# Second weight chunk of each sub-layer: its lo part made on GpSimd, and two of its products moved ahead of the gate sums

**Profiler page.** One profiled execution on the slowest core, in us unless ns is written; L12 is line 12 of the kernel. 1 busy time (PEld: TensorE's weight loads), 2 busy tenths in 40 slices (PEclk: granted clock), 3 DMA queues, 4 the chain that ended last, 5 costly groups with the idle time before them and its releaser, 6 DMA issues.

```text
span 1508.4 us, 20567 instructions
## 1 busy us (share of the span) xinstructions
PE 1482.3 (98%) x8011; PEld 1264.7 (84%) x8011; DVE 1168.1 (77%) x1399; ACT 803.9 (53%) x996; POOL 165.5 (11%) x96
## 2 busy tenths in 40 slices
PE   7999999999999999999999999999999999999998
PEld 5688888997978887888878888799988888888886
DVE  6888777867899878788687887766878988776563
ACT  4544455566473456555465564654746545555553
POOL 0000003213311110000000000040324011000000
PEclk9999999999999999999999999999999999999999
DMA  9899866555677847788667887555566777566652
GB/s 348 287 315 309 329 222 195 168 159 188 213 241 246 278 169 230 258 277 285 234 220 256 275 276 248 173 181 164 163 204 226 246 265 240 170 185 190 188 190 98
DMA packets 203877, 343.46 MB, mean 228 GB/s; under 512 B 18546, under 2 KB 118130, under 8 KB 203780
## 3 DMA queue, kind: packets, MB, share of 16 engines
q1 hardware_dynamic: 185636, 276.08, 56.1%
q10 hardware_dynamic: 18144, 66.07, 12.8%
HBM read 341.05 MB, written 1.05 MB: 227 GB/s over the span
## 4 chain that ended last, share of the span: by engine, by line
PE 87%; DVE 8%; ACT 2%; issue 2%; DMA 0%; POOL 0%; ACTq 0%; SPq 0%; DVEq 0%; POOLq 0%
PE ps L802 12%; PE ps L767 11%; PE ps L768 10%; PE ps L760 10%; PE ps L882 6%; PE ps L883 6%; PE ps L881 6%; PE ps L807 6%; PE ps L1224 4%; PE ps L1226 4%; PE ps L1225 4%; DVE w_lo L1614 2%; DVE ada_acc L1630 1%; PE ps L839 1%; PE ps L922 1%
## 5 line engine op out<-in xcount | busy, mean ns | idle before, releaser
L1614 DVE TENSOR_TENSOR w_lo<-w_raw,w_hi 128x1024 fp32r<-128x1024 f32 x480 | 611.0, 1297 | 103.2 <-ACT w_hi L1293 102.9
L1293 ACT ACTIVATE w_hi<-w_raw 128x1024 fp32r<-128x1024 f32 x490 | 505.2, 1051 | 285.3 <-DMA w_raw<-in_w_ffn_in 80.8
L767 PE MATMUL ps<-w_hi,h_both 128*128 128x512 f32 x626 | 248.6, 397 | 0.8
L768 PE MATMUL ps<-w_lo,h_both 128*128 128x512 f32 x626 | 244.8, 391 | 0.0
L760 PE MATMUL ps<-w_hi,h_both 128*128 128x512 f32 x626 | 242.4, 391 | 0.0
L802 PE MATMUL ps<-h_both,w_hi 128*128 128x512 f32 x768 | 206.6, 394 | 0.0
L1630 DVE SCALAR_TENSOR_TENSOR ada_acc<-ada_slab,c_silu,ada_acc 128x1024 f32<-128x1024 f32 x128 | 187.1, 1462 | 12.6 <-DMA ada_slab<-in_w_ada 12.6
L1224 PE MATMUL ps<-h_both,w_hi 128*128 128x256 f32 x640 | 183.0, 286 | 0.0
L1225 PE MATMUL ps<-h_both,w_hi 128*128 128x256 f32 x640 | 181.1, 283 | 0.0
L1226 PE MATMUL ps<-h_both,w_lo 128*128 128x256 f32 x640 | 181.0, 283 | 0.0
L802 PEld LDWEIGHTS ps<-h_both,w_hi 128*128 128x128 f32 x768 | 132.9, 189 | 19.2
(11 more groups left out here) (301 smaller groups left out, 1859.4 us busy)
## 6 DMA issues: line engine op xcount, KB each, us to landing
w_raw<-in_w_ffn_in SPq DMA_DIRECT2D x352, 256.0 KB, 3.7
w_raw<-in_w_in SPq DMA_DIRECT2D x168, 512.0 KB, 3.5
ada_slab<-in_w_ada ACTq DMA_DIRECT2D x126, 512.0 KB, 4.6
w_raw<-in_w_ffn_out SPq DMA_DIRECT2D x88, 512.0 KB, 4.1
ada_slab_first<-in_w_ada SPq DMA_DIRECT2D x16, 512.0 KB, 7.5
w_raw<-in_w_ssm_out SPq DMA_DIRECT2D x16, 512.0 KB, 4.4
w_raw<-in_w_out SPq DMA_DIRECT2D x16, 512.0 KB, 3.5
w_raw<-in_w_pool_out SPq DMA_DIRECT2D x8, 512.0 KB, 3.6
```

The costliest lines, as they stand in the source:

```text
L767: mm(out, hi[:, k, tok(tt)], wh[:, cs], start=(k == 0), stop=False)
L768: mm(out, hi[:, k, tok(tt)], wl[:, cs], start=False, stop=False)
L1293: fn(WH[:, n % N_HI, 0:width], RAW[:, n % N_RAW, 0:width], ACT.Copy).then_inc(w_hi, 1)
L1614: dve.tensor_tensor(WL[:, n % N_RAW, 0:width], RAW[:, n % N_RAW, 0:width], WH[:, n % N_HI, 0:width], ALU.subtract).then_inc(w_lo, 1)
```

**Timings so far.**

| what | before |
|---|---|
| device time, median of 3 runs (lowest to highest) | 1510.05 us (1509.92 to 1511.38) |
| span of the profiled execution | 1508.4 us |
| mean granted TensorE clock | 0.998 |
| TensorE busy, share of the span | 1482.3 us, 98% |
| VectorE busy | 1168.1 us, 77% |
| ScalarE busy | 803.9 us, 53% |
| GpSimd busy | 165.5 us, 11% |
| VectorE lo parts of weight chunks, count and mean | 480, 1297 ns |

**Reference program.**

```python
for i in range(DEPTH):
    mod = silu(c) @ w_ada[i] + b_ada[i]
    sh1, sc1, g1, sh2, sc2, g2, sh3, sc3, g3 = split(mod, 9)
    h = rms_norm(x, norm_pre[i, 0]) * (1 + sc1) + sh1
    y = swiglu_ffn(h, w_ffn_in[i, 0], w_ffn_out[i, 0])
    x = x + 0.5 * g1 * rms_norm(y, norm_post[i, 0])
    h = rms_norm(x, norm_pre[i, 1]) * (1 + sc2) + sh2
    y = hybrid_mixer(h, w_in[i], ...)
    x = x + g2 * rms_norm(y, norm_post[i, 1])
    h = rms_norm(x, norm_pre[i, 2]) * (1 + sc3) + sh3
    y = swiglu_ffn(h, w_ffn_in[i, 1], w_ffn_out[i, 1])
    x = x + 0.5 * g3 * rms_norm(y, norm_post[i, 2])
```

**Patch.** For each sub-layer but the first, GpSimd makes the lo part of chunk 1, and VectorE skips that chunk. GpSimd does it after clearing two of the accumulators and ahead of clearing the third. TensorE does the first tile's two products with that lo part (k = 2 and 3) right after the first tile's products with the hi weights of chunk 3, so ahead of the gate sums and the turn of the second tile; before, they came after the second tile's products with chunk 1.

```diff
@@ splits_on_pool(g)
-    return s % 3 == 1 and c in (15, 17, 19, 21, 23)
+    return s % 3 == 1 and c in (15, 17, 19, 21, 23) or s > 0 and c == 1
@@ first_tokens(s), TensorE, in the branch tt == 0 and j >= 1
                                 mm(PS[:, 6, :], HH[:, k, tok(0)], wh[:, cs], start=False, stop=False)
                                 mm(PS[:, 6, :], HL[:, k, tok(0)], wh[:, cs], start=False, stop=False)
+                            if j == 3:
+                                _, wl = weights(BASE[s] + 1)
+                                for k in (2, 3):
+                                    mm(PS[:, 6, :], HH[:, k, tok(0)], wl[:, (k % 2) * HALF:(k % 2 + 1) * HALF], start=False,
+                                       stop=False)
                             continue
...
-                        if tt and j >= 1:
+                        if tt and j >= 2:
                             _, wl = weights(g)
                             for k in (2 * j, 2 * j + 1):
                                 ins = mm(PS[:, 6, :], HH[:, k, tok(0)], wl[:, (k % 2) * HALF:(k % 2 + 1) * HALF], start=False,
@@ ffn(s), GpSimd
                 cleared(s)
+                if s:
+                    split(BASE[s] + 1)
                 gate_cleared(s)
```

**Predicted.** TensorE, nearly always busy outside the starts' 7.9 us of waits, was taken to set the end; 0.46 us from the moved products and 0.04 per start gave 5 x 0.50 = 2.5 us, so 1507.6 us, range 1505.6 to 1509.4.

**Outcome.** New time over old: 1.0034, so close to no change.

The kernel got slower: 1514.72 us (median of 5, 1514.67 to 1516.0) against 1509.92 us (median of 5, 1508.78 to 1511.38) for the kernel before, a ratio of 1.0034 with a 95% interval of 1.0023 to 1.0044. The profiled execution took 1514.68 us, its span is 1512.9 us against 1508.4.

The account below looks back on a forecast made before the run.

Parts of the forecast that it names:

- GpSimd to be idle there: At each sub-layer's start, GpSimd has room for the lo part of chunk 1, needing about 2.50 us.
- the right rival: At each start, GpSimd's split holds VectorE's first-tile work up 1.25 us; each loses 0.7 us, kernel 1513.6 us; slower 0.07.
- 0.08: Before the first turn: VectorE's first-tile work ends at 574.86 against a turn at 574.94, 0.08 us taken off the hold.
- The split came when the prediction said: In the third sub-layer's start, GpSimd's split is done near 572.7; the lo part is needed by about 580.
- The moved pair of products: Two products per start go ahead of the gate sums, into the second turn's wait, which shrinks by 0.46 us.
- The two products that had waited for VectorE's lo part of h: On the second tile, VectorE loses a split of about 1.3 us; these products gain perhaps 0.04 us per start.
- the prediction had 0.50: Gain per sub-layer start, over five starts: 5 x 0.50 = 2.5 us.
- Later stages keep what a start gains or loses: Behind the starts, later stages keep the 2.5 us gain, since TensorE hardly waits in them.

**Why the prediction was wrong.**

**The main cause.** The change has GpSimd make the lo part of one weight chunk at each start (its split). That split reads SBUF while VectorE updates the residual with an instruction whose two operands both lie in SBUF. VectorE's second update stood still until the split was done: the pair took 3.56 us in place of 1.42, at all five starts. With GpSimd's split alone, the products left where they were, the kernel took 1517.5 us against 1509.8; with the products' move alone 1507.1 us; with both, but the split put off until VectorE had finished h of the first tile, 1506.3 us. The Trainium skill, page "SBUF — State Buffer", section "Who interferes with whom", says that a VectorE instruction with two SBUF inputs contends with a GpSimd instruction that reads SBUF, not with one that only writes it, and that what they share is locked by one at a time. By that rule a held update loses about what is left of the split, and the trace agrees: 2.14 us lost beside a split of 2.68 us that had itself begun 0.4 us before the first update was done.

**The step that failed.** The prediction took GpSimd to be idle there, and put what its split does to VectorE at nothing in its sum. It named the right rival, that the split would hold VectorE up beside the first tile's work, but priced it at 1.25 us, half of the split, for which it had no row, and gave it a 7% chance. The hold was 2.14 us, and 1.74 us of it reached TensorE at each start: the distance from its last product ahead of the first turn to the next one behind it grew from 1.02 us (574.71 to 575.73) to 2.76 us (575.67 to 578.43). So 0.40 us was slack, where the rival reckoned with 0.08: it let the turn wait for both of VectorE's steps of h, and the turn begins with the first (after the change at 577.36, while the two steps ran from 576.55 to 577.96).

**What was right.** The split came when the prediction said: it ended at 573.86 in a start that ran 0.97 us late, so at 572.9 against 572.7. The moved pair of products, put at 0.46 us, shrinks the second turn's wait by that: 1.57 to 1.10 us. The two products that had waited for VectorE's lo part of h take 0.46 in place of 0.50 us, the 0.04 that the prediction guessed. With the split put off, four of the five starts gained 0.42 to 0.58 us, where the prediction had 0.50. Later stages keep what a start gains or loses, to about 0.1 us.

**The sum, corrected.** Per start, the first turn costs 1.74 us, the second turn's wait gives back 0.47 and the lo part of h 0.04: 1.74 - 0.47 - 0.04 = 1.23 us. In the traces, the changed kernel's lateness grew from 0.97 to 2.24 us over the third sub-layer's start and to 3.55 us over the fourth's: 1.27 and 1.31 us. Over the fifth's it fell by 0.32 us, because there the kernel before ran a stretch at TensorE's lower granted clock (0.54 over 3.70 us), behind a wait of 1.60 us, which cost 1.57 us, and the changed kernel didn't. So 5 x 1.23 - 1.57 = 4.6 us, where the spans of these two executions differ by 4.5; the medians differ by 4.8, of executions in which the place of such stretches isn't on record.

**It could have been read before.** In the trace of the kernel before GpSimd and VectorE already meet like this in the mixer. There VectorE's own split of a weight chunk (1.22 us elsewhere) and its accumulation (1.28 us elsewhere) take 2.38 and 3.43 us, each ending 1.1 us, nearly its own usual length, behind the end of a GpSimd instruction (397.78 and 401.14), while the instruction at 395.35, which reads PSUM, isn't held (VectorE's and GpSimd's lines alone):

```profile
395.35 1.23 DVE L1939 TENSOR_TENSOR ret_q<-ps,consts 128x1024 f32<-128x1024 f32 x1 [4.12 <-ACT rotary_swap L1493]
395.39 2.39 POOL L2213 TENSOR_TENSOR rotary_swap<-rotary_swap,consts 128x1024 f32<-128x1024 f32 x1 [6.38 <-ACT rotary_swap L1493]
396.49 2.38 DVE L1614 TENSOR_TENSOR w_lo<-w_raw,w_hi 128x1024 fp32r<-128x1024 f32 x1
397.87 3.27 POOL L2215 TENSOR_TENSOR ret_q<-ret_q,rotary_swap 128x1024 f32<-128x1024 f32 x1
398.79 3.43 DVE L1630 SCALAR_TENSOR_TENSOR ada_acc<-ada_slab,c_silu,ada_acc 128x1024 f32<-128x1024 f32 x1
```

The mean of VectorE's splits, 1297 ns over 480 of them, hides it.

**What to carry to other kernels.**

An idle GpSimd isn't free room: before an instruction that reads SBUF goes there, look at what VectorE does at that very time, and put it beside instructions that read PSUM, not beside those with two operands in SBUF on the path to the next stage. A split that held VectorE for 2.14 us at one place held nothing when it began 4.7 us later beside other instructions, and the kernel went from 1514.7 to 1506.3 us. In the trace before, look for the same VectorE instruction at two lengths, one of them beside GpSimd: the mean over a line doesn't show it.

**What the runs showed of the hardware.**

A VectorE instruction with two operands in SBUF was held while GpSimd read SBUF, not while it only wrote there: its clearing of 128x1024 (0.95 us, from 584.89 in the changed kernel) only writes SBUF, and VectorE's steps of h beside it, with both operands in SBUF, took their usual 1.41 us.

```profile
584.89 0.95 POOL L2153 MEMSET ada_acc<- 128x1024 f32 x1 [11.04 <-PE ps L939]
...
585.12 1.41 DVE L1766 SCALAR_TENSOR_TENSOR y_tok<-y_tok,small_columns,shift_row 128x512 f32<-128x512 f32 x2
```

The hold seems to go both ways: the split that began during the first update took 2.68 us, beside PSUM reads 2.40. In the mixer of the kernel before, splits on GpSimd that began 0.47 and 0.26 us before the end of one of VectorE's splits (266.90 and 274.16) took 2.73 and 2.51 us, and one beside VectorE instructions that read PSUM (280.21) 2.42. No run was made for this.

At one start of the five traces, TensorE's granted clock fell to its 1.2 GHz level: behind a wait of 1.60 us and eight transposes at the fifth sub-layer's start of the kernel before (granted clock 0.57 from 966 to 970 us), at a cost of 1.57 us; behind waits of 1.57 to 1.60 us at the other four starts it didn't. With the changed kernel's waits of 1.30 and 1.10 us no such stretch stands at any start, nor with the 1.31 and 1.55 us of the kernel with GpSimd's split alone. In the trace of the products' move alone the clock fell once too, not at a start but in the first 16 us of the program (0.78 from 8 to 12 us). Why it fell where it did stays open.
